# Output product of block 3 ahead of the transposes of block 0, and three up tiles begun on their first 256 columns in every pass

## What was changed

Block 3's output product (M3) comes before the transposes of block 0 (T0) and N2 before T1. Three up tiles, 0 to 2, are begun on columns 0 to 255 in each pass; before it was tiles 0 and 1, and none in pass 0. In pass 0 the upper part of such a tile is one product of 320 columns; a tile that was not begun takes 512 and 64 columns as two.

```diff
     def wout_order(p):
-        head = ("M0", "M1", "N0", "M2", "N1", "T0", "M3", "T1", "N2")
-        for step in head + (("M4", "T2", "N3", "T3", "N4", "T4") if p == 0 else ("U0", "T2", "N3", "U1", "T3")):
+        head = ("M0", "M1", "N0", "M2", "N1", "M3", "T0", "N2", "T1", "U0")
+        for step in head + (("M4", "T2", "N3", "U1", "T3", "N4", "U2", "T4") if p == 0 else ("T2", "N3", "U1", "U2", "T3")):
             yield step[0], int(step[1])
+
+    NLOW = 3
+    high = lambda p, x: slice(256, ncol(p)) if x else slice(0, 256)
...
         def up_half(p, i, x):                       # TensorE; ScalarE and VectorE alike
-            w, si = wt("up", p, i), ("low", 0)[x]
+            w, si, cols = wt("up", p, i), ("low", 0)[x], high(p, x)
             for oc in range(4):
...
-                    m = P.matmul(psb[k][:, 0:256], lhsT=w[:, kc, oc * 128:(oc + 1) * 128], rhs=h2T[:, kc, x * 256:x * 256 + 256], start=(kc == 0), stop=(kc == KC - 1))
+                    m = P.matmul(psb[k][:, 0:cols.stop - cols.start], lhsT=w[:, kc, oc * 128:(oc + 1) * 128], rhs=h2T[:, kc, cols], start=(kc == 0), stop=(kc == KC - 1))
...
             for i in range(8):
-                if p > 0 and i < 2:
+                if i < NLOW:
                     up_half(p, i, 1)
                 else:
                     up_part(p, i, range(len(segs(p))))
...
             if stage == "up":                       # what a weight load of this buffer waits for
-                return ("pe.mm", "up", p, i, 3, len(segs(p)) - 1)
+                return ("pe.mm", "up", p, i, 3, len(segs(p)) - 1 if i >= NLOW else 0)
```

More of the change, by code:

```diff
@@ L914, in down @@
                             if hf == 0 and b == 0:
-                                for si in range(len(segs(p))):
+                                for si in range(len(segs(p)) if (fg * 8 + f) // 4 >= NLOW else 1):
                                     q.wait_ge(*on("dve.aT", p, (fg * 8 + f) // 4, f % 4, si))
@@ L1283, in up_half @@
         def up_half(p, i, x):
-            c0, si = x * 256, ("low", 0)[x]
+            si, cols = ("low", 0)[x], high(p, x)
             for oc in range(4):
                 q.wait_ge(*on("pe.mm", "up", p, i, oc, si))
[L1287 to L1290, removed]
+                for c in ((256, 512) if x else (0,)):
+                    if (oc % 2, c) in taken:
+                        q.wait_ge(*on(*taken[oc % 2, c]))
+                A.activation(out=rtmp[oc % 2][:, cols], in_=psb[BANK[("up", p, i, oc, si)]][:, 0:cols.stop - cols.start], func=AF.Relu).then_inc(*done("act.relu", p, i, oc, si))
+                for c in ((256, 512) if x else (0,)):
+                    taken[oc % 2, c] = ("dve.aT", p, i, oc, si)
         def up_part(p, i, parts):
@@ L1629, in up_half @@
         def up_half(p, i, x):
-            c0, si = x * 256, ("low", 0)[x]
+            si, cols = ("low", 0)[x], high(p, x)
             for oc in range(4):
                 q.wait_ge(*on("act.relu", p, i, oc, si))
-                V.tensor_tensor(out=aT[:, i * 4 + oc, c0:c0 + 256], in0=psb[BANK[("up", p, i, oc, si)]][:, 0:256], in1=rtmp[oc % 2][:, c0:c0 + 256], op=ALU.mult).then_inc(*done("dve.aT", p, i, oc, si))
+                V.tensor_tensor(out=aT[:, i * 4 + oc, cols], in0=psb[BANK[("up", p, i, oc, si)]][:, 0:cols.stop - cols.start], in1=rtmp[oc % 2][:, cols], op=ALU.mult).then_inc(*done("dve.aT", p, i, oc, si))
         def up_part(p, i, parts):
```

## The computation

```python
merged = gate_a * o_a + gate_b * o_b
m = merged @ w_out                       # 1024 -> 1024
x = x + _rms_norm(m, post_mix_g)
h2 = _rms_norm(x, pre_ffn_g)
f = jnp.square(jax.nn.relu(h2 @ w_ff_up)) @ w_ff_down   # 1024 -> 4096 -> 1024
x = x + _rms_norm(f, post_ffn_g)
```

## Baseline

| | us |
|---|---|
| median of 3 runs | 2107.46 |
| lowest and highest | 2099.99, 2111.7 |
| the profiled execution's own time | 2101.76 |
| its span on the slowest core (core 5) | 2100.4 |
| spans of the 8 cores | 2066.7 to 2100.4 |
| TensorE busy with products, core 5 | 1741.0 (83%) |
| VectorE, ScalarE, GpSimd busy | 969.5, 997.0, 439.0 |

### One profiled run, no edit

One profiled execution on the slowest core, in us unless ns is written; L12 is line 12 of the kernel. 1 busy time (PEld: TensorE's weight loads), 2 busy tenths in 40 slices (PEclk: granted clock), 3 DMA queues, 4 the chain that ended last, 5 costly groups with the idle time before them and its releaser, 6 DMA issues.

```text
span 2100.4 us, 55171 instructions; the slowest of 8 cores (2066.7 to 2100.4 us)
## 1 busy us (share of the span) xinstructions
PE 1741.0 (83%) x21892; PEld 973.5 (46%) x21892; DVE 969.5 (46%) x1538; ACT 997.0 (47%) x2032; POOL 439.0 (21%) x552
## 2 busy tenths in 40 slices
PE   3867767598799977789799977788799977789798
PEld 1436654254354435644444445543454445644443
DVE  2585514523431675435441674434440674445432
ACT  4755533543432844554442854544342844554421
POOL 4231132114100321121300321121300321122300
PEclk9888989699899989999999999999999998999999
DMA  7350145888585642177797632177797532177695
GB/s 142 45 86 4 24 102 119 157 191 138 123 156 90 141 76 43 24 144 154 147 172 132 147 63 43 24 140 147 135 187 138 142 70 43 24 146 156 118 164 119
DMA packets 89711, 231.91 MB, mean 110 GB/s; under 512 B 40115, under 2 KB 54451, under 8 KB 74069
## 3 DMA queue, kind: packets, MB, share of 16 engines
q0 software_dynamic: 33840, 171.39, 47.5%
q1 hardware_dynamic: 55621, 57.00, 9.4%
HBM read 375.07 MB, written 15.27 MB: 186 GB/s over the span
## 4 chain that ended last, share of the span: by engine, by line
PE 63%; issue 9%; DVE 9%; ACT 8%; DMA 7%; POOL 2%; SPq 0%; DVEq 0%; ACTq 0%; POOLq 0%
PE psall L491 20%; PE psall L917 11%; PE psall L888 9%; PE psall L833 3%; DMA wball<-w_wide 3%; PE psall L607 2%; DMA SH<-taps 2%; PE psall L587 2%; PE psall L558 2%; PE psall L858 1%; PE psall L877 1%; PE psall L571 1%; POOL SH L1741 1%; DVE SH L1428 1%; DMA SH<-SH 1%
## 5 line engine op out<-in xcount | busy, mean ns | idle before, releaser
L491 PE MATMUL psall<-hT,wball 128*128 128x512 bf16 (+2 forms) x2320 | 473.3, 359 | 35.8 <-DMA wball<-w_wide 19.3
L491 PEld LDWEIGHTS psall<-hT,wball 128*128 128x128 bf16 x2320 | 201.3, 101 | 265.9 <-issue 83.7
L917 PE MATMUL psall<-SH 128*128 128x512 bf16 (+1 forms) x1088 | 237.5, 379 | 0.0
L1466 DVE TENSOR_TENSOR SH<-psall,SH 128x512 bf16<-128x512 f32 x161 | 106.7, 687 | 193.1 <-ACT SH L1076 174.8
L888 PE MATMUL psall<-SH 128*128 128x512 bf16 (+1 forms) x1088 | 192.5, 338 | 1.0 <-ACT SH L1277 1.0
L917 PEld LDWEIGHTS psall<-SH 128*128 128x128 bf16 (+1 forms) x1088 | 106.0, 99 | 130.1 <-issue 5.9
L888 PEld LDWEIGHTS psall<-SH 128*128 128x128 bf16 x1088 | 89.7, 99 | 98.5 <-issue 4.5
L1079 ACT CAST SH<-psall 128x512 bf16<-128x512 f32 x161 | 95.6, 604 | 77.1 <-PE psall L587 77.0
L833 PE MATMUL psall<-SH 128*64 128x512 bf16 x1024 | 123.0, 394 | 10.3 <-DMA SH<-taps 10.1
L587 PE MATMUL psall<-SH 64*64 64x64 bf16 x4128 | 100.0, 198 | 28.5 <-issue 16.6
L1359 DVE SCALAR_TENSOR_TENSOR SH<-psall,pneg,SH 128x512 bf16<-128x512 f32 (+1 forms) x104 | 77.2, 742 | 94.1 <-ACT SH L965 79.4
(11 more groups left out here) (257 smaller groups left out, 3182.7 us busy)
## 6 DMA issues: line engine op xcount, KB each, us to landing
SH<-w_wide POOLq DMA_DIRECT2D x64, 1024.0 KB, 13.1
wball<-w_wide POOLq DMA_DIRECT2D x56, 1024.0 KB, 10.0
wball<-w_narrow POOLq DMA_DIRECT2D x52, 512.0 KB, 11.0
SH<-taps POOLq DMA_DIRECT2D x32, 512.0 KB, 9.0
xu<-x_p SPq DMA_DIRECT2D x22, 512.0 KB, 6.8
SH<-xu SPq DMA_DIRECT2D x64, 135.5 KB, 8.6
gain<-gains SPq DMA_DIRECT2D x16, 512.0 KB, 6.6
y_p<-SH SPq DMA_DIRECT2D x16, 512.0 KB, 2.7
```

The lines of the kernel that those rows point to most:

```text
L491: m = P.matmul(psb[bs[si]][:, 0:c1 - c0], lhsT=w[:, k, oc * 128:(oc + 1) * 128], rhs=rhs[:, k, c0:c1], start=(k == 0), stop=(k == nk - 1))
L917: m = P.matmul(psb[ks[b]][0:r, :], lhsT=aT[:, fg * 8 + f, b * 128:b * 128 + r], rhs=w[:, f, :], start=(fg == 0 and f == 0), stop=(fg == 3 ...
L1466: V.tensor_tensor(out=zof(ci, lev), in0=zz, in1=zof(ci, lev - 1), op=ALU.add).then_inc(*done("dve.ZZ", p, ci, lev))
```

## Expected

Around the change TensorE was taken to wait for row normalisations running through ScalarE, VectorE and GpSimd. Passes 1 to 3 were to save 5 us and pass 0 5 to 6 us: 2107.5 - 10.5 = 2097 us, between 2085 and 2109 us.

## On the chip

Run time went down by 1.2%.

| | before, us | after, us |
|---|---|---|
| median of all executions | 2103.97 (4) | 2081.57 (4) |
| lowest | 2099.99 | 2077.43 |
| the profiled execution's own time | 2101.76 | 2082.79 |
| mean of the 8 cores' spans in it | 2086.4 | 2067.4 |

The time falls by 1.16%: the ratio after to before is 0.9884, with a 95% interval of 0.9849 to 0.9919. In some executions (one of the four after, of 2256.94 us) a chip runs the cores of one die, 0 to 3 or 4 to 7, at a lower granted TensorE clock than those of the other; such executions, or such a die, are left out of the ratios and means here. Times are compared with those of the kernel before on the same chip.

A forecast was written before the change was run, and what follows sets the result against it.

The forecast's parts named there:

- the sum: Whole kernel: 5 us from passes 1 to 3 plus 5 to 6 us from pass 0, 10.5 us in all.
- Pass 0 wins 5 to 6 us: Pass 0's up tiles: 11.4 us of products go into TensorE's waits, less 5.5 us by which the normalisation chain lengthens.
- Both terms of it: Pass 0: 11.4 us of up products for three tiles moved into waits, and a chain longer by 5.5 us.
- Passes 1 to 3 win about 1.7 us each, 5 us in all: Passes 1 to 3: one low half less behind the last h2T copy, that copy 2 to 3 us later.
- most of the 3.75 us gap ahead of block 0's transposes would move to those of block 1: Passes 1 to 3: M3 fills the gap, but block 1's transposes still wait for a normalisation ending at 1029.58 us.
- would start 1.2 us earlier: Passes 1 to 3: first low half starts 1.2 us earlier, since ScalarE meets block 3's squares sooner.
- The strongest way to the other side: Low halves' relus and multiplications delay the last h2T copy by all the tiles save; narrower products, later weight loads: about 2112 us.

## Afterwards

### Why the prediction was wrong in size

The prediction was 2097 us, 10.5 us less than the 2107.5 us before, within 2085 to 2109 us. Measured were 2081.57 us, 22 us less than the median before of all executions (2103.97 us), and below the range. The direction was right, and so was the forecast for pass 0; passes 1 to 3 won less than forecast. **The step that failed is the sum: it took the change to act in the feed-forward part alone.** That part gave 8.5 of the 19.0 us by which the mean core's span fell, less than the forecast 10.5 us, and over half of the gain came outside of it.

- *Pass 0 wins 5 to 6 us.* It won 5.5 us (108.1 to 102.6 us on the mean core), and with the change in pass 0 alone the mean span of four cores was 6.6 us shorter. Both terms of it were a little small, and the two errors nearly cancelled: the last copy into `h2T`, for which the stage `up` waits, comes 7.1 us later (41.1 to 48.2 us after the first output product), where 5.5 us was forecast, and the up products behind it are 12.6 us shorter (67.0 to 54.4 us), where 11.4 us was.
- *Passes 1 to 3 win about 1.7 us each, 5 us in all.* They won 1.3, 0.3 and 1.4 us, 3 us in all. The last copy comes 3.1 us later (forecast 2 to 3 us) and the up products are 4.2 us shorter. That most of the 3.75 us gap ahead of block 0's transposes would move to those of block 1 was right: 4.73 us stand there now, ended by the normalisation that takes 3.40 us. That the first low half (a begun tile's product on columns 0 to 255) would start 1.2 us earlier was too much: it starts 27.0 us after the first output product, against 27.5 us before (mean of 8 cores, passes 1 to 3). And a term was left out: that low half takes 5.85 us on the mean instead of 3.65 us, as TensorE comes out of the longer wait at a lower clock (on core 5 in pass 1 a granted clock of 0.58, nearer to its lower level of 1.2 GHz than to 2.4). The low halves then hold block 3's transposes back, which start 2.7 us after their normalisation has ended there; that these 2.2 us are what passes 1 to 3 fell short by is read from the timeline and was not tested by a run.
- *What the sum left out: the banks of pass 2, 4 us.* The projections of pass 2, from the last down product of the pass before to the first product of the chunks, went from 85.5 to 81.4 us. With three begun tiles the up tiles of a pass ask for 44 PSUM banks instead of 40, so pass 2 starts four banks on in the round of eight, and its first sums, which always use the same bank, wait until ScalarE has read one bank and no longer five; they need none of what is read there. That wait had cost 2.50 us of idle time and then some 3.6 us at a clock of 0.50. Moving the banks alone, in the kernel before, gave 81.0 us; moving them back in the changed kernel gave 84.5 us.
- *What the sum left out: the place of TensorE's code, 4 us in one tail.* A third begun tile adds 32 products and as many weight loads to each later pass, 64 instructions. In the kernel before all eight cores stop for 0.6 to 4.2 us at one instruction at the end of pass 2's chunks, until a 16 KiB packet of code has come; the tail, from the chunks' last level products to the convolution, took 22.5 us. In the changed kernel the stop isn't there, and it takes 18.3 us. With 32 products of no use and their weight loads, and nothing else, put into the kernel before, it took 17.8 us. That run as a whole gained 10.8 us, so the code's place may have given the change more than this tail shows; where is open. TensorE doesn't stop less in all: stops of over 0.4 us that wait for nothing and end 1.1 to 1.7 us behind a code packet sum to 44.8 us of TensorE's time per core before and 44.8 us after. In the tail of pass 2 they fall from 3.0 to 0.4 us; in the chunks of pass 2 they rise from 9.4 to 10.8 us, and the chunks take 125.3 us instead of 124.5 us.
- *The strongest way to the other side*, a last copy of `h2T` later by all that the tiles save, with weight loads too late, did not come about: the copy is later by 7.1 us in pass 0 and 3.1 us in the others, against 12.6 and 4.2 us saved. The products of the up tiles still show no DMA among what they wait for.

Together: 8.5 us in the feed-forward stretches, 4 us from the banks and 4 us from the code's place in one tail, of the 19.0 us by which the mean core's span fell in the profiled executions. What is left, 3.5 us ahead of pass 3, 1.4 us in the convolution of pass 2 and smaller parts, was not assigned; the first 500 us of the program, the same work in both, differ by 3.0 us the other way. That the projections and the tail of pass 2 got shorter because all before them ends earlier is refuted: with pass 0 alone changed, and ending some 6 us earlier, they still took 85.0 and 21.8 us.

### What to carry to other kernels

A change can be worth more or less than what it does in its own stage, because it shifts all that is handed out in turn behind it: count the requests for buffers per round before and after, and look where each pass or loop starts in the rotation. Then compare the two traces stage by stage over the whole span and all cores, not only where the diff acts, and when a gain lies in untouched code, make the shift alone (by moving the rotation, or adding instructions that do nothing) before calling it a gain of the idea. An experiment that shifts a rotation must do so where the next buffers have long been free, or it adds a wait of its own: here the same shift made the projections 87 us at one place and 81 us at another.

### What the runs showed of the hardware

- TensorE stopped inside rows of products that wait for nothing until code arrived: 101 stops of over 1.2 us on eight cores, every one ended 1.2 to 1.6 us after a packet of 16,384 bytes had landed. Where the records are complete, all come at the same place in a block of 256 of TensorE's instructions. Of the 101, 99 lie in rows of small products (64 x 64 and the like, 0.03 us from one pair to the next). What makes a packet late isn't shown; it isn't other loads alone, as the DMA engines were under 5% busy in the 10 us before the end of 50 of the stops.
- After 2.50 us of idle time, and a few products of fp32, TensorE's granted clock was 0.50 over the next 3.6 us: with that wait gone the stretch was 4 us shorter. A row of 32 products of 256 columns took 3.65 us in all 24 cases behind 2.11 to 2.44 us of idle time, and 5.06 to 6.57 us in all 24 behind 4.5 to 5.1 us, a row of eight transposes and 1.46 us.
- Adding 64 instructions of no use to a kernel of 55,171 lowered the mean span of cores 0 to 3 from 2091.2 us (6 executions) to 2080.4 us (3 executions).
